# Moving the mixer's residual-row loads to ScalarE's queue and splitting the conv-output shuffle by quarters

## The edit

The four `xr` loads leave SyncE's program and go to ScalarE's, each with the same wait on its store. In iterations 2 to 7 they stand behind the row norms and pool copies of the iteration (so behind the four `xin` loads issued there) and ahead of the squares of the convolution's output; for the last two blocks they stand ahead of the silu of block 6 and among the evictions of the folded query weights. `shuffle_y` waits for each quarter of `ysl` by itself and issues that quarter's four DMAs, where it waited for the whole and then issued all 16.

```diff
+            def load_xr(b):
+                for i in range(4):
+                    if b:
+                        e.wait_ge(*d_st[i].at((b - 1, i)))
+                    e.dma_start(out=xr[:, i, :], in_=mix_rows(dx, b, i)).then_inc(*d_xr[i].ev((b, i), 16))
...
                         normed("mix", (it + 1) * 4 + g, xin[:, g, :])
                         load_next(it + 2, g)
                     upool(it, g)
+                if it >= 2:
+                    load_xr(it - 2)
                 if it >= 1:
                     conv_sq(it - 1, 0)
...
                 normed("mem", i, xin[:, i, :])
+            load_xr(NB - 2)
             silu(NB - 2, 0)
...
             for h in range(4):
+                if h == 1:
+                    load_xr(NB - 1)
                 for k in range(0, KD, 2):
                     e.wait_ge(*m_a.at((h, k)))
...
             def shuffle_y(b):
-                e.wait_ge(*yln.at((b, 3)))
                 if b:
                     e.wait_ge(*m_wout.at((b - 1, 7)))
-                for p in range(4):
-                    for q in range(4):
+                for q in range(4):
+                    e.wait_ge(*yln.at((b, q)))
+                    for p in range(4):
                         e.dma_start(out=yT[q * 32:(q + 1) * 32, 0:4, p * 128:(p + 1) * 128],
                                     in_=ysl[p * 32:(p + 1) * 32, q * 4:(q + 1) * 4, :]).then_inc(*d_y.ev(b, 16))
...
                 if it >= 2:
-                    for i in range(4):
-                        if it >= 3:
-                            e.wait_ge(*d_st[i].at((it - 3, i)))
-                        e.dma_start(out=xr[:, i, :], in_=mix_rows(dx, it - 2, i)).then_inc(*d_xr[i].ev((it - 2, i), 16))
                     shuffle_y(it - 2)
```

## The program it belongs to

```python
# x (16, 2048, 1024) f32
h = rmsnorm(x, norm_mix_g)
u = h @ w_in                                  # 1024 -> 1536
y_conv = conformer_conv_mixer(u[..., :1024])  # GLU, depthwise conv (31), layernorm, silu -> 512
y_pool = pooling_mixer(u[..., 1024:])         # trailing means, per-group 128x128 map -> 512
x = x + concat(y_conv, y_pool) @ w_out        # the mixer's residual add
x = x + memory_cross_attention(rmsnorm(x), ...)
x = x + conv_ffn(rmsnorm(x), ...)
return rmsnorm(x, norm_final_g)
```

## Baseline

| what | value |
|---|---|
| time, median of 3 runs (lowest to highest) | 1795.95 us (1792.12 to 1797.11) |
| the profiled execution: time, span of its slowest core | 1802.73 us, 1801.2 us (the 8 cores: 1765.6 to 1801.2) |
| busy share of the span: PE / VectorE / ScalarE / GpSimd | 90% / 66% / 46% / 30% |
| the mixer on the slowest core | about the first 563 us |
| a stretch of one iteration, 296 to 361 us: TensorE busy, granted clock, DMA share | 47.70 of 65.00 us, 0.87, 0.79 |
| the next one, 361 to 409 us: TensorE busy, granted clock, DMA share | 47.70 of 48.00 us, 1.00, 0.52 |

### One profiled run, no edit

One profiled execution on the slowest core, in us unless ns is written; L12 is line 12 of the kernel. 1 busy time (PEld: TensorE's weight loads), 2 busy tenths in 40 slices (PEclk: granted clock), 3 DMA queues, 4 the chain that ended last, 5 costly groups with the idle time before them and its releaser, 6 DMA issues.

```text
span 1801.2 us, 30290 instructions; the slowest of 8 cores (1765.6 to 1801.2 us)
## 1 busy us (share of the span) xinstructions
PE 1627.1 (90%) x8528; PEld 780.7 (43%) x8528; DVE 1192.3 (66%) x2341; ACT 833.1 (46%) x1695; POOL 538.7 (30%) x784
## 2 busy tenths in 40 slices
PE   3789889698769669999899999999999999999997
PEld 1345435354423224444344444444444444444433
DVE  4465556474753537777797877878778787786763
ACT  3342444154332546666555445454454544544431
POOL 5655515554200000000143333333223333333320
PEclk9778799899889879999999999999999999999999
DMA  7567888647764786566654454555555545453412
GB/s 173 109 138 132 191 165 154 177 147 152 183 163 158 166 189 181 179 175 177 238 161 175 127 189 151 160 186 153 183 158 158 184 151 192 158 150 125 139 71 85
DMA packets 172486, 288.30 MB, mean 160 GB/s; under 512 B 111904, under 2 KB 114080, under 8 KB 171040
## 3 DMA queue, kind: packets, MB, share of 16 engines
q1 hardware_dynamic: 162624, 236.41, 43.0%
q0 software_dynamic: 4512, 31.07, 11.9%
q10 hardware_dynamic: 5184, 18.88, 3.5%
HBM read 241.86 MB, written 61.87 MB: 169 GB/s over the span
## 4 chain that ended last, share of the span: by engine, by line
PE 71%; DMA 12%; DVE 5%; SPq 5%; issue 4%; ACT 2%; DVEq 0%; ACTq 0%; POOLq 0%; POOL 0%
PE pmb L269 69%; DMA t<-t 5%; DMA x<-t 5%; SPq L1118 5%; DMA t<-x 3%; DVE t L804 1%; PE pmb L317 1%; ACT t L516 1%; PE ptb L388 1%; DVE t L761 0%; PE ptb L277 0%; DVE t L766 0%; DVE t L807 0%; ACT t L471 0%; ACT t L482 0%
## 5 line engine op out<-in xcount | busy, mean ns | idle before, releaser
L269 PE MATMUL pmb<-t,t 128*128 128x512 bf16 x6816 | 1525.2, 386 | 108.2 <-DMA t<-t 70.5
L269 PEld LDWEIGHTS pmb<-t,t 128*128 128x128 bf16 x6816 | 672.2, 99 | 932.3 <-issue 199.1
L1023 POOL TENSOR_TENSOR t<-t 128x512 bf16<-128x512 f32 x176 | 231.2, 1313 | 400.7 <-ACT t L554 347.8
L804 DVE SCALAR_TENSOR_TENSOR t<-pmb,t,t 128x511 f32<-128x511 f32 x352 | 261.9, 744 | 105.3 <-POOL t L1015 81.3
L548 ACT ACTIVATE t<-pmb,t 128x512 f32<-128x512 f32 x352 | 274.8, 785 | 77.2 <-PE pmb L269 77.1
L807 DVE SCALAR_TENSOR_TENSOR t<-pmb,t,t 128x510 f32<-128x510 f32 x352 | 263.3, 748 | 38.5 <-DVE t L804 2.3
L766 DVE TENSOR_TENSOR t<-pmb,t 128x512 f32<-128x512 f32 x192 | 130.7, 687 | 155.7 <-PE pmb L269 155.6
L471 ACT ACTIVATE t<-t 128x1024 bf16<-128x1024 f32 x132 | 139.3, 1055 | 188.5 <-DVE t L766 161.3
L1015 POOL TENSOR_TENSOR t<-t,t 128x2 f32<-128x2 f32 x264 | 68.6, 260 | 440.0 <-ACT t L548 372.5
L554 ACT ACTIVATE t<-t 128x512 f32<-128x512 f32 x176 | 110.6, 628 | 73.4 <-DVE t L807 73.2
L547 ACT COPY t<-pmb 128x2 f32<-128x2 f32 x264 | 41.4, 157 | 170.4 <-PE pmb L269 170.1
(11 more groups left out here) (84 smaller groups left out, 908.5 us busy)
## 6 DMA issues: line engine op xcount, KB each, us to landing
t<-wub SPq DMA_DIRECT2D x176, 512.0 KB, 3.8
t<-x SPq DMA_DIRECT2D x128, 512.0 KB, 5.4
x<-t SPq DMA_DIRECT2D x64, 512.0 KB, 3.5
t<-x ACTq DMA_DIRECT2D x32, 512.0 KB, 10.8
out<-t SPq DMA_DIRECT2D x32, 512.0 KB, 5.0
wub<-w_up POOLq DMA_DIRECT2D x4, 2816.0 KB, 31.7
t<-t SPq DMA_DIRECT2D x256, 32.0 KB, 3.8
t<-w_down POOLq DMA_DIRECT2D x1, 5632.0 KB, 42.1
```

Of the source, the lines that this page charges most:

```text
L269: ins = e.matmul(out, lhsT=l, rhs=r, start=(i == 0), stop=(i == n - 1))
L804: e.scalar_tensor_tensor(out=a[:, 1:512], in0=bk[:, 0:511], scalar=vcol(V_FW + ch * 3 + 1), in1=a[:, 1:512], op0=ALU.mult, op1=ALU.add).th ...
L1023: e.tensor_tensor(out=actT[b % 2][:, j, :], in0=aGV[n % NA][:, 0, :], in1=aGV[n % NA][:, 1, :], op=ALU.mult).then_inc(*fgt.ev((b, j)))
```

## A guess before measuring

The prediction took the mixer to be bound by a chain through SyncE's program order. About 34 us of vanished waits, less 17 us given back, took 1796 us to 1779 us, range 1758 to 1797.

## On the chip

Run time went down by 0.55%.

The changed kernel takes 1781.8 us against 1791.31 us of the kernel before (medians of 11 runs each): ratio 0.9945, 95% interval 0.992 to 0.997. The forecast was 1779 us with a range of 1758 to 1797. The ratios leave out runs in which the cores of a die ran slower at a lower clock.

A forecast was written before the change was run, and what follows sets the result against it.

The forecast's parts named there:

- The step that failed: Mixer: the store's landing leaves the shuffles' path, so of 7 waits, 51.1 us of TensorE, two thirds vanish, about 34 us.
- The give-back: Mixer: about half the gain, 17 us, lost to late residual rows and to last blocks' shuffles competing with weight loads.
- The rival of the forecast: Mixer: residual rows land some 10 us later, ScalarE blocks before squares, layernorm and silu slip; about 1805 us, slower 0.12.

## Review

### Why the prediction was right in its time and wrong in its cause

**The main cause.** The kernel became faster because the first shuffles of the convolution's output start when the first quarter of silu is done and not when the last is, some 5 us earlier. That part alone took 0.9909 of the time before (0.9874 to 0.9944), as much as the whole change beside it on the same chip (0.9898, 0.9865 to 0.9931). The new order of the 16 DMAs behind the old wait gave 0.9984, within the noise. Moving the residual loads to ScalarE alone gave 1.0016 (0.9978 to 1.0054): no gain.

**The step that failed** was the one that carried the sum: that the change "takes the store's landing out of the shuffles' way", whereby two thirds of TensorE's waits for shuffles vanish, about 34 us. It was read from one iteration in which SyncE stood 30.43 us before a residual load and issued the shuffles only then, and was put to all 7 waits, 51.1 us on the slowest core. The same trace shows that only those of blocks 1, 2, 3 and 7, 28.9 us, were for shuffles held up so; in blocks 0, 5 and 6, 22.2 us, SyncE issued the first shuffle within 0.1 us of silu's end. And the change took only 5.7 us off the 51.1: 45.4 us were left. That the shuffles come free of the stores is true: with the loads alone on ScalarE the output projection of block 1 waited 0.2 us for its shuffle instead of 5.7, and that of block 3 4.8 instead of 9.0. But two things took this back. A SyncE that stood waiting had also kept the shuffle of block 2 out of a busy stretch of the DMA engines: before, it started at 260.7 us, behind a cast (GpSimd's DMA that brings a quarter of the ConvFFN's w_up to bf16, four in the mixer) that had landed at 253.1; with the loads alone on ScalarE it started at 251.5 us, 12 us before the cast landed. And the residual loads now run beside the shuffles: in block 0, where SyncE has no store to wait for and starts the shuffle as silu ends in either kernel, they had landed 15 us before silu's start and now land beside the last shuffles (averages over the cores). The waits before blocks 2 and 0 grew from 6.2 and 3.0 to 10.9 and 8.9 us, and the sum over the first six blocks rose from 29.8 to 37.7 us.

**What holds the shuffles up there** can be read from the DMA engines' packets by queue (packets, MB, share of 16 engines). q1 is SyncE's queue, q10 ScalarE's, q0 GpSimd's with the casts. The kernel before (core 1), from 152 to 160 us, while block 0's shuffle runs:
```profile
q10 hardware_dynamic: 374, 1.32, 41.8%
q1 hardware_dynamic: 2384, 0.54, 31.8%
```
The changed kernel (core 7), the same stretch:
```profile
q10 hardware_dynamic: 672, 2.44, 92.0%
q1 hardware_dynamic: 671, 0.15, 8.9%
```
and from 136 to 144 us, while a cast runs:
```profile
q0 software_dynamic: 42, 0.95, 99.8%
q10 hardware_dynamic: 15, 0.06, 4.1%
q1 hardware_dynamic: 44, 0.01, 1.1%
```
Where two queues have work all the time, they take turns packet by packet, 671 against 672 and 44 against 42 (q10 has work in only part of the second stretch). A shuffle's packet is 0.2 KB on average (0.15 MB by 671), a load's 3.6 KB and a cast's 23 KB, so the shuffle gets equal turns and a small share of the time. Before the change the residual rows stood on SyncE's own queue, ahead of the shuffle; on ScalarE's they add their packets to those it has to alternate with. The Trainium skill says something near this in "DMA: Bandwidth & Descriptors", sections "Issuing engines are not separate DMA queues" and "Queues, rings and completion order": transfers of all issuing engines run on the same 16 DMA engines, which go round the queues by packets. The trace agrees that the queues take turns, with the numbers above; the Trainium skill's packet is a bundle of some 9 to 17 descriptors, and no run here shows how many of them one packet of the profile holds. Two experiments isolate it. With ScalarE holding the residual loads until the shuffle had landed, the waits before blocks 0 and 2 fell from 11.7 and 14.6 us to 1.3 and 3.2, and the kernel took 0.9873 of the time before (0.9753 to 0.9993). With the casts moved out of the shuffles' way instead, both waits were 0. So it takes both: the cast draws the shuffle out until the residual loads come beside it.

**The term that was left out** is the split. The prediction counted 7 waits and did not ask which start of the shuffle each depended on. In block 5, where no cast runs, the store has landed in time and the wait (5.9 us on average before) hangs on silu's end, 16 issues of 0.7 us each and the landing. The landing is short until GpSimd starts its loads of the attention's key weights, `w_k`, and long behind that. Core 0 of the kernel before, the 11 shuffles issued from 418.2 to 425.5 us, the loads of `w_k`, and the last 5 shuffles:
```profile
DMA to landing us min/median/max: 1.9/1.9/2.9
```
```profile
425.38 1.88 POOL L1079 DMA_DIRECT2D t<-w_k  x2 [23.58 <-PE pmb L269]
```
```profile
DMA to landing us min/median/max: 6.9/7.5/9.0
```
With the split alone (core 0) all 16 are issued from 399.6 to 409.7 us, and `w_k` only at 412.1:
```profile
DMA to landing us min/median/max: 1.9/2.3/2.7
```
An earlier start takes the wait away: 0 us with the split, 7.0 us with the new order alone, 8.8 us with the loads alone. In block 6 it is the same with the next weights, `w_v` and `w_o`: TensorE's wait for that shuffle was 11.8 us before, 11.1 with the new order alone, and 5.3 and 7.2 in the two runs of the split alone. No run moved these weight loads, so their part is read from the traces alone.

**The give-back** was forecast as 17 us, to late residual rows and to the last blocks. On the slowest cores of the two profiles it was about 23 us: 11 in block 2, 5 in block 0 and 6.6 behind block 5. Late residual rows were not among the first two; these are the shuffles above. Late rows are what stopped the kernel with the casts moved ahead of the pooling tree, where VectorE waited 52.1 us for them and the gain was gone (1.0027). In the last blocks the trace of the changed kernel shows ScalarE, in front of the silu of block 6, standing behind its own residual load for a store that had not landed (waits of ScalarE, core 7):
```profile
ACT t L516 <- DMA x<-t: 18.7, 1, 18.7
```
and then the 16 shuffles of that block taking 29.73 us to issue, where they took 11.85 us in the kernel before (core 1):
```profile
462.20 29.73 SPq L1130 DMA_DIRECT2D t<-t  x16
```
```profile
475.79 11.85 SPq L1118 DMA_DIRECT2D t<-t  x16
```
They now run beside GpSimd's loads of `w_v` and `w_o`, issued at 462.25 us. TensorE's wait for this shuffle, 11.8 us before and less with the split alone, is 15.3 us with the whole change and 14.2 us with the loads alone on ScalarE: here the move takes away what the split gains. The rival of the forecast, a ScalarE that stands blocked and late residual rows for 1805 us, thus had its first half right in places; its second did not show in this kernel, as it did where the casts were moved.

**Why the time still came out near.** A gain of 34 us was put to the loads and half of it taken back on a guess. In fact the loads' gain was taken back in full, and the split, priced at nothing, made the 0.55% that were measured. The forecast took 17 us off 1796 us; measured were 9.5 us off 1791.31 us, the median of the longer series, and so the two times lie within 3 us. That is luck: had the diff held the loads alone, the same argument would have forecast a gain where there was none.

**What stays open** is how much of the whole change's gain is shorter waiting and how much is TensorE's clock. Averages over all cores mix in the stretch at a granted clock of 0.81, which four cores of the profiled execution before had and whose presence does not follow the kernel. Over the cores without it (in the changed kernel all eight, of which two had it for 15 us) TensorE's idle time is 170.6 us before, 168.9 us with the whole change and 160.1 us with the split alone; its busy time, for the same 8528 matmuls, is 1608.7, 1603.7 and 1606.9 us. For the split alone most of the gain is thus shorter waiting, while the whole change hardly shortens it in its execution. One execution of each does not settle the shares, nor why the whole change gained 0.55% on one chip and 1.02% on another.

### What to carry to other kernels

A transfer that waits in program order behind a slow one is also kept out of that one's traffic: before moving the slow one to another queue, look at what else moves in the stretch that the freed transfer will now run in. A small-packet transfer on a critical path was best started here as early as its data allowed, piece by piece (0.9909); holding back large loads that were not yet due until it had landed took the waits of two blocks from 11.7 and 14.6 us to 1.3 and 3.2. And where a change has two parts, price each by itself: here the part that looked large on the chain gained nothing that could be measured, and the small one as much as both together.

### What the hardware showed that was not expected

DMA queues alternate by packets and not by bytes: in 8 us of the changed kernel 671 packets of SyncE's shuffle went with 672 of ScalarE's loads, at 8.9% and 92.0% of the DMA engines' time. Within a cast 44 of the shuffle's went with 42 of the cast's, at 1.1% and 99.8%.

A wait of TensorE cost more than its length: in the changed kernel the iteration with the 16.2 us wait ran at a granted clock of 0.87 on average, 0.50 from 280 to 284 us, just behind the wait, and 1.00 again from 288 us on. Its 347 matmuls took 49.35 us, where 346 at 1.00 throughout took 46.70 us.

A granted clock of 0.81 was seen on some cores for about 140 us of the mixer while others of the same execution fell below 1.00 only around their waits: from 124 to 220 us core 1 of the kernel before was busy for 90.88 us at 0.81, core 2 for 78.98 us at 0.91 on average.
